# Order of work in a state space stage: U turned before the third value tile, states' scans between the kernels, turns of Y by halves, and query blocks built among the attention heads

**Profile.** How to read it: one execution, slowest core, us unless ns; L and a number is a source line. 1 busy time by engine, 2 the same in 40 slices (tenths; PEclk the granted TensorE clock), 3 DMA queues, 4 the chain that set the end, 5 groups by cost and what they waited for, 6 DMA issues and landing times.

```text
span 975.8 us, 13283 instructions
## 1 busy us (share of the span) xinstructions
PE 877.5 (90%) x4914; PEld 503.2 (52%) x4914; DVE 401.1 (41%) x1085; ACT 210.8 (22%) x503; POOL 164.9 (17%) x227
## 2 busy tenths in 40 slices
PE   5999989899789998999999899999999999991954
PEld 2444436445434855455454684555765657560521
DVE  1642382863554754454343441336842211110105
ACT  1411123121333521341010340221011111110102
POOL 0132310000022642040111220010110111110004
PEclk9999998899889999999999899999999999995987
DMA  9663123525393062563540315429799999998794
GB/s 350 260 132 65 53 60 112 167 108 155 127 371 163 3 257 87 212 230 122 224 164 0 130 59 201 173 79 421 286 418 420 401 418 425 425 421 372 310 385 193
DMA packets 43854, 218.61 MB, mean 224 GB/s; under 512 B 6925, under 2 KB 13589, under 8 KB 31296
## 3 DMA queue, kind: packets, MB, share of 16 engines
q1 hardware_dynamic: 33648, 188.56, 49.4%
q0 software_dynamic: 8128, 21.35, 6.8%
q10 hardware_dynamic: 2016, 7.86, 2.1%
HBM read 194.84 MB, written 27.68 MB: 228 GB/s over the span
## 4 chain that ended last, share of the span: by engine, by line
PE 76%; DMA 11%; DVE 6%; SPq 2%; ACT 2%; issue 2%; POOL 1%; ACTq 0%; POOLq 0%; DVEq 0%
PE banks L862 29%; PE banks L551 10%; PE banks L1241 7%; PE banks L563 5%; DMA arena<-in_exp_dn 3%; PE banks L892 3%; DMA arena<-in_exp_gu 3%; SPq L754 2%; DVE arena L1886 2%; DMA arena<-in_ck_t 2%; PE banks L1222 2%; PE banks L545 1%; DMA arena<-in_x_t 1%; PE banks L1041 1%; PE banks L979 1%
## 5 line engine op out<-in xcount | busy, mean ns | idle before, releaser
L862 PE MATMUL banks<-arena 128*128 128x512 f32 (+1 forms) x816 | 354.4, 585 | 3.8 <-DVE arena L2305 3.0
L862 PEld LDWEIGHTS banks<-arena 128*128 128x128 f32 x816 | 152.6, 193 | 169.4 <-issue 163.5
L551 PE MATMUL banks<-arena 128*64 128x256 f32 (+2 forms) x1024 | 124.9, 397 | 29.5 <-DMA arena<-in_exp_gu 28.3
L551 PEld LDWEIGHTS banks<-arena 128*64 128x64 f32 (+2 forms) x1024 | 87.4, 145 | 71.3 <-issue 42.8
L1886 DVE TENSOR_TENSOR arena<-arena 128x16 f32<-128x16 f32 (+13 forms) x220 | 84.9, 386 | 85.9 <-ACT arena L1576 32.9
L1241 PE MATMUL banks<-arena 128*128 128x512 f32 x160 | 71.5, 597 | 0.0
L563 PE MATMUL banks<-arena 128*64 128x512 f32 (+2 forms) x256 | 63.8, 611 | 8.5 <-ACT arena L1678 7.1
L2614 DVE SCALAR_TENSOR_TENSOR arena<-arena,banks 128x256 f32<-128x256 f32 x17 | 7.2, 421 | 142.6 <-ACT arena L1673 142.6
L1717 POOL TENSOR_SCALAR arena<-arena 128x2 f32<-128x2 f32 (+5 forms) x35 | 7.7, 220 | 309.8 <-DVE arena L2079 116.7
L1241 PEld LDWEIGHTS banks<-arena 128*128 128x128 f32 x160 | 29.4, 190 | 33.7 <-issue 33.7
L1843 POOL DMA_INDIRECT moe_scratch<-arena,out_idx x16 | 16.1, 1008 | 180.4 <-ACT arena L1683 180.4
(11 more groups left out here) (312 smaller groups left out, 1006.6 us busy)
## 6 DMA issues: line engine op xcount, KB each, us to landing
arena<-in_exp_gu SPq DMA_DIRECT2D x32, 2048.0 KB, 17.6
arena<-in_exp_dn SPq DMA_DIRECT2D x32, 1024.0 KB, 21.9
arena<-in_dense_w SPq DMA_DIRECT2D x14, 2048.0 KB, 10.1
arena<-in_ck_t SPq DMA_DIRECT2D x8, 1024.0 KB, 7.2
arena<-in_cv SPq DMA_DIRECT2D x8, 1024.0 KB, 5.7
arena<-in_cmk_t SPq DMA_DIRECT2D x8, 1024.0 KB, 6.9
arena<-in_cmv SPq DMA_DIRECT2D x8, 1024.0 KB, 5.4
arena<-in_x_rows SPq DMA_DIRECT2D x2, 2560.0 KB, 14.0
```

Of the source, the lines that this page charges most:

```text
L551: last = nc.tensor.matmul(moe_bank(2 + half)[r0:r0 + n, 0:FF], x[:, k, r0:r0 + n], w[:, k, half * FF:(half + 1) * FF], start=(k == 0), sto ...
L862: last = nc.tensor.matmul(ps[:, 0:n], lhs(i), rhs(i), start=(i == 0), stop=(i == k - 1))
```

**Starting point.**

| what | value |
|---|---|
| profiled execution, its own time | 977.6 us |
| its span in the trace | 975.8 us |
| TensorE matmuls busy | 877.5 us, 90% |
| VectorE / ScalarE busy | 401.1 us, 41% / 210.8 us, 22% |
| granted TensorE clock over the span | 0.958 |
| ScalarE turns U (L1411) | 141.73 to 145.33 us |
| third value tile's last product ends | 141.10 us |
| V out of PSUM, first half (L1439) | ends 159.32 us |
| states of the first half on VectorE, after the last kernel | 169.57 to 183.90 us |
| of that, up to the end of the two scans | 169.57 to 176.00 us |
| 48 fill products, first half / second half | 158.76 to 179.63 / 227.01 to 247.88 us |
| a group of 8 L984 matmuls at the start of Y / at its end | 1.15 / 0.67 us |
| L939, 16 turns, first half / second half | 3.32 / 1.91 us |
| first 8 L862 products after the query blocks / the 8 after them | 6.33 / 3.70 us |
| granted clock 145.4 to 158.8 / 183.9 to 198.7 / 253.6 to 267.6 / 274.7 to 284.0 us | 0.75 / 0.79 / 0.83 / 0.90 |
| granted clock 158.8 to 179.7 / 198.7 to 227.0 / 227.0 to 247.9 us | 1.00 / 1.00 / 1.00 |

**Reference program.**

```python
def ssm_scan(u, lam_bar, b_bar, c, d_skip, s0):
    ug = u.reshape(bsz, t, SSM_GROUPS, SSM_GROUP)
    bu = jnp.einsum('gpc,btgc->btgp', b_bar, ug)
    if s0 is not None:
        bu = bu.at[:, 0].add(lam_bar * s0)
    _, states = lax.associative_scan(combine, (a, bu), axis=1)     # s[t] = lam_bar s[t-1] + bu[t]
    y = jnp.einsum('gcp,btgp->btgc', c, states).real
    return y + d_skip * ug, states[:, -1]
```

**Change tried.** ScalarE turns U before it copies out the third value tile instead of after it. VectorE no longer finishes all four K before the states: it does K 0 and 1, the states to the end of the scans, K 2, the real part, K 3, the rest. TensorE waits before the turns of Y for the two output tiles that the turn reads instead of all four. The query blocks are built in pieces within the loop over head pairs (the memset at m = 2, one pair of heads each at m = 3 to 6).

```diff
@@ TensorE
-                pe.wait_ge(drained["Y"], 4 * hf + 4)
                 for i in range(4):
                     ps = claim(pe, ("YT", 4 * hf + i)).rearrange("p (a b) -> p a b", a=4)
+                    pe.wait_ge(drained["Y"], 4 * hf + 2 * (i // 2) + 2)
@@ ScalarE
-            for t in range(3):
+            for t in range(2):
                 v_out_rows(t)
-                if t < 2:
-                    qkT(8 + t)
+                qkT(8 + t)
             act.wait_ge(S["ssm_landed"], 80)
             A(U.rearrange(...), Uc.rearrange(...), ACT.Copy).then_inc(S["U_turned"], 1)
+            v_out_rows(2)
@@ VectorE
-            def kernels(hf):
-                for i in range(4):
+            def kernels(hf, units):
+                for i in units:
...
             def states(hf):
+                kernels(hf, (0, 1))
...
                 link(v.tensor_tensor_scan(flat(wi), flat(rho_t), flat(zz), 0.0, ALU.mult, ALU.add))
+                kernels(hf, (2,))
...
                 tt(fin[:, 0, s, 0:1], z[:, :, PCH - 1:PCH], zz[:, :, PCH - 1:PCH], ALU.subtract)
+                kernels(hf, (3,))
...
-            kernels(0)
             states(0)
...
-            kernels(1)
             states(1)
...
-            link(v.memset(qblk, 0.0))
-            for a in range(NPAIR):
-                for h2 in range(2):
-                    lo = HD * h2
-                    ins = v.tensor_copy(qblk[lo:lo + HD, :, a, SQ * h2:SQ * h2 + SQ],
-                                        qT[lo:lo + HD, a, TP:T].rearrange("p (b s) -> p b s", s=SQ))
-            ins.then_inc(S["qblk_ready"], 1)
...
+            def query_blocks(a):
+                (the two copies of pair a; after the last pair then_inc(S["qblk_ready"], 1))
...
             for m in range(NPU):
...
                 if m >= 2:
                     pv_out(m - 2)
+                if m == 2:
+                    link(v.memset(qblk, 0.0))
+                if 3 <= m < 3 + NPAIR:
+                    query_blocks(m - 3)
```

More of the change, by code:

```diff
@@ L2243, in out_rows @@
                 v.scalar_tensor_tensor(x, bank((kind, i)), rstd_g[:, col:col + 1], x, ALU.mult, ALU.add).then_inc(drained[kind], 1)
+            def query_blocks(a):
+                for h2 in range(2):
+                    lo = HD * h2
+                    ins = v.tensor_copy(qblk[lo:lo + HD, :, a, SQ * h2:SQ * h2 + SQ],
+                                        qT[lo:lo + HD, a, TP:T].rearrange("p (b s) -> p b s", s=SQ))
+                if a == NPAIR - 1:
+                    ins.then_inc(S["qblk_ready"], 1)
             attn_in(0)
```

**Forecast.** TensorE was taken to bound this stretch, busy but for four holes, each followed by half-clock work. The gains, 7.2 + 15.5 + 3.4 = 26 us, gave 951 us, range 945 to 959.

**After the run.** The kernel now needs 2.8% less time.

The changed kernel takes 949.39 us (four runs, 947.38 to 953.21) against 976.68 us before on the same chip. The ratio is 0.9723, 95% interval 0.9705 to 0.9742: 27 us, or 2.8%, less. Its profiled execution took 949.68 us, with a span of 947.9 us and a mean granted clock of 0.971 (before: 975.8 us and 0.958).

A forecast was written before the change was run, and what follows sets the result against it.

The forecast's parts named there:

- four holes: TensorE's waits before the turns of U, before each Y and before the heads' first turns, each followed by half-clock work.
- the fourth: TensorE's 1.96 us wait before the heads' first turns, behind memset and query copies; 2.4 us plus 1 us of clock.
- the first hole: TensorE's 4.28 us wait for ScalarE to turn U; closes, turns of U and G speed up; about 7.2 us.
- the second and third: TensorE's 4.32 and 5.78 us waits for states before Y; close with slow clock and half the turns' waits; 15.5 us.
- The slack: Both halves' states were to end before the 48 fill products do, by 3 to 4 us.
- the possible next limit: At the heads, the bias transfer, issued after Y, may become what sets the start; no size given.
- VectorE's work among the heads is free: The memset and query copies, moved among the heads, fall into VectorE's idle time; no cost counted.
- All later work hangs on TensorE: After the four holes, the whole gain of 26 us stays to the kernel's end.
- The strongest way to the other side: Late Kt copies keep Y holes, query copies slow the heads: 19 us lost against 10 won, 986 us; slower: chance 0.02.

**Why the prediction was right.**

The prediction was 951 us, 26 us less than before, and the median is 949.39 us. The direction, the mechanism (four holes of TensorE close, and the slow work behind them goes with them) and the sizes of the first three holes held; at the fourth the total came close by two errors that went against each other.

The main cause of the outcome is that TensorE no longer stands idle in the state space stage, above all before the two output products Y, where the states are now ready in time. Doing only that part (states' scans between the kernels) took 960.56 us against 976.42 us, 15.3 us by the ratio, of the 27 us of the whole change; turning U early alone gave 7.4 us; with only the query blocks put back ahead of the heads, the whole change lost 3.0 us. With the 0.5 us that the traces leave to the turns by halves, the parts sum to 26.2 us. A large interaction of the parts isn't seen, but the intervals, of some 2 us to either side for each part, would hide one of a few us.

Split the other way, by the two traces, about 17 us are waits that ended: 4.28 for U, 4.32 and 5.78 for the states, twice 0.61 for the turns of Y, 1.27 and 0.2 at the heads. About 11 us are the same work done faster. The 48 turns of U and G went from 7.42 to 4.05 us, the two Y, up to the wait for their turns, from 12.29 and 11.64 to 9.47 us each, and 8 records of products among the heads from 6.33 to 3.70 us. That the idle time caused the slowness of U, G and Y, and not the kind of work, was shown by a kernel that kept the first three waits but filled them with overwritten products: the 32 turns of U started as long after the third value tile's products as before (11.3 us) and took 2.43 instead of 4.36 us, and the kernel took 970.34 us against 976.20. That is 5.5 us less (3.6 to 7.2), where the trace shows 8.4 us of slow work gone from these places; later waits, for transfers and at half clock, took part of it back.

Point by point:

- **The sums.** The terms of the first hole add to 7.45 us and not 7.2 (4.28 for the wait, 4.36 - 2.64 for the turns of U, 3.32 - 1.91 for those of G), those of the second and third to 16.1 us and not 15.5 (4.32 + 5.78, twice 2.4, twice 0.58). With the 3.4 us of the fourth, the prediction's own terms give 26.9 us and 949.8 us, closer than the 951 us that it states.
- **First hole: 7.2 us were predicted.** From the traces it is 7.8 us, from the run of that part alone 7.4 us. U had landed in time: ScalarE began its turn at 134.68 us, right after the second value tile, and was done at 138.3 us, 2.4 us before TensorE needed it.
- **The two holes before Y and the turns: 15.5 us were predicted.** By the starts of the same instructions in both traces, from the fill products to Y and from Y to the products behind its turns, they gave 4.49 + 3.24 + 5.94 + 2.59 = 16.3 us. VectorE was to do products and scans in its waits for transfers and so end the first half's states some 8 us sooner, the second's a little more. Measured from the start of the fill products, the states end 8.0 us sooner in the first half and 8.6 us in the second. The slack was predicted at 3 to 4 us and is 3.6 us in the first half and 2.7 us in the second (states ready at 229.3, Y at 232.0 us). In the second half the copy of K 3, the last of the four kernels, still waited 0.94 us for a transfer. The fear that delayed transfers would reach Y too late did not come true in either half.
- **The heads: 3.4 us were predicted,** 2.4 for the hole and 1 for the clock. The heads gave 1.92 + 2.64 = 4.6 us, and in other proportions. The hole shrank by only 1.27 us, because VectorE now waits 2.29 us for the bias table; the prediction had named that transfer as the possible next limit but had still counted the whole hole of 1.96 us and more (the wait of 0.42 us behind it stayed). Small waits and turns around it gave the rest of the 1.92 us. The clock gave 2.63 us and not 1; as other kernels with nearly the same hole show (below), that gain was not sure, and here luck had a part in it. The two errors of the sizing went against each other and left 1.2 us too little.
- **VectorE's work among the heads is free,** as predicted: the lead of 28.84 us that the kernel has at the second 8 records of products among the heads is the same 28.84 us some 95 us later, at the first wait after the heads (386.58 us before, 357.74 us after).
- **"All later work hangs on TensorE":** nearly. Of 28.8 us at the second group of head products, 27.9 us are left at the end of the span; of the 0.9 us lost, 0.7 us went in the attention of the running streams, where TensorE's waits for transfers of cached keys are 1.39 + 0.94 + 1.21 us instead of 1.61 + 1.26 us.

The strongest way to the other side, 986 us, needed the Y holes to stay and the heads to run at a granted clock of 0.81. The holes closed, and the heads ran at 1.00 (0.97 before). No run shows a clock of 0.81 there.

The Trainium skill's page "TensorE: Matmul & The Clock Gate", in Part 1, states that the array runs at 1.2 GHz when it has been idle and at 2.4 GHz once it is busy, and that its clock gate has no step between these two. The traces agree: in the kernel before, the granted clock is 0.50 from 184 to 188 us, behind a hole, and 1.00 from 192 to 196 us in the same kind of work; the same group of 8 records takes 1.15 us there and 0.67 us later, and 0.67 us with the hole closed or filled.

**What to carry to other kernels.**

Price a wait of the matrix engine together with the work behind it: here 17 us of closed waits brought 11 us more of clock. Behind a hole of 2 us, take that second part as a chance and not as a sure gain. Where an engine waits for its own small transfers (6.27 and 3.94 us on VectorE), look for independent work further down its program that others wait for, and check that the slack of whoever uses the transfers' result bears the delay. Before counting a whole hole, ask which other condition would end next; here a transfer of 1 MB kept 0.7 of 2.0 us. And follow a gain to the end of the kernel: waits for transfers further down can take a part back.

**What the runs showed of the hardware.**

How much slow clock a short hole leaves is not fixed by the hole. The heads' first turns waited 1.96 to 2.17 us and then 0.42 us in six kernels; the 8 records of products behind them took 6.33 us in the kernel before, 5.36 us in the whole change with the query blocks put back ahead of the heads, 5.40 us in the kernel before with only the states' order changed, and 3.70 us, the full-clock time, with only U turned early and in both kernels whose three larger waits were filled with overwritten products. The holes of 4.3 to 5.8 us that were left idle were followed by slow work in each profile. And a hole of 2.55 us after the heads was followed by slow work in the kernel before and in the one whose three larger waits were filled to their length, but the same work took 7.60 us in the first and 9.22 us in the second. So a gain that rests on the clock behind a hole of 2 us can be there or not, and 2.6 us of this change are of that kind.

The Trainium skill's page "TensorE: Matmul & The Clock Gate" says in Part 1, of the number of slow matmuls at the start of a kernel, that it is "run-variable". No run here shows a kernel's start, and each profile is of another kernel; but the 3.70 to 6.33 us behind nearly the same hole are in keeping with it. So is the scatter within one kernel: of the four runs of the changed one, the fastest (947.38 us) had a granted clock of 0.974 and the slowest (953.21 us) 0.966.

One matmul instruction of 128x512 in f32 is two records in the trace, 0.43 us each at the full clock: 18 for nine, 7.89 us. Taking one record for one instruction doubled the length of a first try at filling the waits with overwritten products.
